# Prompt attention of a hybrid decoder step: half of the softmax normalisation moved from VectorE to GpSimd

## The chip, the cores and the metric

The kernel runs on one core of one Trainium2 chip. The metric is the time of one execution in device microseconds (us): the median of several runs. TensorE (PE in the profile) multiplies matrices, VectorE (DVE) and ScalarE (ACT) work elementwise, GpSimd (POOL) works elementwise and issues DMAs of its own, SyncE (SP) issues DMAs. The engines run side by side, each in the order of its own program, and are tied together by semaphores: an instruction of one counts a semaphore up, a wait on another engine stops until the count is reached.

## What is computed

One layer of a decoder for a prompt of 1024 tokens and for 32 decode tokens: a joint projection, gated linear attention beside sparse softmax attention, an output projection, and a mixture of experts. The change lies in the sparse attention of the prompt. There are 8 query heads in 2 key heads (4 query heads each) of 64 columns. For each query only the 256 best keys of an indexer stay visible:

```python
s = jnp.einsum('btngd,btsnd->btngs', qg, k_sel) * DSA_HEAD_DIM ** -0.5
s = jnp.where(valid[:, :, None, None, :], s, -jnp.inf)
p = jax.nn.softmax(s, axis=-1)
o = jnp.einsum('btngs,btsnd->btngd', p, v_sel)
```

The kernel computes the scores against all keys up to the query's tile, adds a mask (0 or a huge number), takes the exponential with the row's sum, multiplies each row with the inverse of its sum, and multiplies with the values.

## The kernel before, in words

The prompt attention works on **units**. A unit is one query tile of 128 tokens (i), one query head of a key head (g) and one key head (n): a row block of 128 x 128(i+1) probabilities in f32. There are 64 units in 8 groups of 8 (`units`, line 542). A group holds a tile pair (7,0), (6,1), (5,2) or (4,3), twice over, for two query heads of each key head. The first four units of a group belong to the longer tile (slot 0), the last four to the shorter one (slot 1). Within a group n alternates: even units are of the first key head, odd units of the second. Two buffers `prob` take turns from group to group.

Each unit passes through four engines:

- TensorE, `score_pair(u)` (line 1299): scores of units u and u+1 into PSUM. From the second pair on it waits until VectorE has emptied the banks (semaphore `s_row_min`, counted by line 2427).
- VectorE, `mask_and_min(u)` (line 2415, its instruction is line 2427): adds the mask, writes the unit to SBUF, and takes the row's extreme.
- ScalarE, `exponent(u)` (line 1882, its instruction is line 1887): the exponential in place, with the sum of the row.
- VectorE, `normalise(u)` (line 2430): the reciprocal of the sum (line 2435), then the unit times the reciprocal, in place (line 2436).

Then TensorE turns the probabilities, block by block of 128 keys (`turn(m)`, line 1334, instruction line 1343), ScalarE copies the turned block out of PSUM (`keep_turned`, line 1895), and TensorE multiplies it with the values (`weigh(m)`, line 1346, instruction line 1353). A group has 9 turns, 72 in all. The first turn of a slot waits for the four normalised units of that slot (`s_prob`).

The order on each engine is written out by hand. VectorE's loop (lines 2439 to 2448) is `mask_and_min(u + 2)`, `normalise(u)`, and for u from 6 to 13 one of the eight steps of a mask that was put off to here (`mask_step`, lines 2314 to 2337). TensorE first computes all four score pairs of group 0 (and parts of the decode attention among them), then goes through the turns in twos (lines 1371 to 1382): two turns, the score pair of the next group where one is due, then the two `weigh` of the turns before.

GpSimd's program (lines 754 to 900) takes no part in the prompt attention. Around it, it does this, in order: when the decode attention has released its buffers (semaphore `s_v_pages_used`, counted by line 1331) it issues 16 DMAs, five in each of three calls of `rep_rows` (lines 760 and 762) and one for `norm2` (line 858), which spread rows of modulation for the output projection; then it waits for `s_h2`, which is counted after the output projection has begun, copies four small tables (lines 862 to 865) and stores tiles of h2 (line 868).

Of the kernel before, what the change touches and what calls it, by code (L numbers as in the profile page):

```python
# [12 lines left out]
ALU = mybir.AluOpType  # L13
# [23 lines left out]
GQ = 4  # L37
# [21 lines left out]
def rows(i):  # L59

    return P if i < NT else NS
# [87 lines left out]
def hybrid_decoder_step(nc, place, a, a_out):  # L149
# [11 lines left out]
    with ExitStack() as ctx:  # L161
        def sb(name, shape, dt=F32):
            return ctx.enter_context(nc.sbuf_tensor(name, shape, dt))

        def sem(name):
            return ctx.enter_context(nc.semaphore(name))
# [3 lines left out]


        n_const = sum(w for _, w in place.values())
        const = sb("const", [P, n_const])

# [24 lines left out]
        def at(offset, *shape, r=P):  # L199
            n = int(np.prod(shape))  # L200
            assert offset + n <= END
            v = mem[0:r, offset:offset + n]
            if len(shape) == 1:
                return v
            names = "abcd"[:len(shape)]
            return v.rearrange(f"p ({' '.join(names)}) -> p {' '.join(names)}",
                               **{names[i]: shape[i] for i in range(1, len(shape))})
# [229 lines left out]
        a_sum = sb("a_sum", [P, NT, 8])  # L437
        a_inv = at(G + 10368, 2 * NT * GQ)
# [53 lines left out]
        s_qk = sem("s_qk")  # L492
        s_exp = sem("s_exp")
        s_prob = sem("s_prob")
        s_o_prompt = sem("s_o_prompt")
        s_turn_kept = sem("s_turn_kept")
        s_turned = sem("s_turned")
# [44 lines left out]
        units = [(k, slot, g, n) for k in range(len(groups)) for slot in range(2) for g in range(2) for n in range(2)]  # L542
        PER_GROUP = 2 * GQ
# [9 lines left out]
        def unit_of(u):  # L553

            k, slot, g, n = units[u]
            (hi, lo), half = groups[k]
            at_c = 0 if slot == 0 else P * (hi + 1)
            i = (hi, lo)[slot]
            return i, 2 * half + g, n, prob[k % 2][:, 2 * n + g, at_c:at_c + P * (i + 1)]
# [194 lines left out]
        def _(pool):  # L754
            own = Own(pool, s_own_pool)

            def rep_rows(dst, chunk, loaded):

                c = slice(chunk * D, (chunk + 1) * D)
                pool.dma_start(dst[:, 0, :], m_dram[0:1, c].to_broadcast([P, D])).then_inc(loaded, 16)  # L760
                for t in range(DT):
                    pool.dma_start(dst[t:NS:DT, 1, :], m_dram[1:1 + NSEQ, c]).then_inc(loaded, 16)
# [74 lines left out]
            for n in range(2):  # L837
                for g in range(GQ):
                    head = (n * GQ + g) * DT
# [16 lines left out]
            rep_rows(shift2, 3, s_rep2_loaded)  # L856
            rep_rows(gain2, 4, s_rep2_loaded)
            pool.dma_start(norm2, a["norm2_g"].to_broadcast([P, D])).then_inc(s_rep2_loaded, 16)


            pool.wait_ge(s_h2, 1)
# [44 lines left out]
        def _(pe):  # L906
            ident = K("ident")
            own = Own(pe, s_own_pe)
# [390 lines left out]
            def score_pair(u):  # L1299

                i, g, _, _ = unit_of(u)
                _, slot, second, _ = units[u]
                if u >= 2:
                    pe.wait_ge(s_row_min, u - 2 if slot == 1 and second else u)
                for s0 in range(0, P * (i + 1), 512):
                    w = min(512, P * (i + 1) - s0)
                    for n in range(2):
                        mm = pe.matmul(psum[:, score_bank(u + n) + s0 // 512, 0:w], dq_t[kv(n), g, cols(i)], dk_t[kv(n), s0:s0 + w],  # L1308
                                       start=True, stop=True)
                        if s0 + w == P * (i + 1):  # L1310
                            mm.then_inc(s_qk, 1)
# [22 lines left out]
            def turn(m):  # L1334

                k, slot, b = turns[m]
                if m >= 2:
                    pe.wait_ge(s_turn_kept, m - 1)
                if b == 0:
                    pe.wait_ge(s_prob, PER_GROUP * k + GQ * (slot + 1))  # L1340
                for q in range(GQ):
                    x = unit_of(PER_GROUP * k + GQ * slot + 2 * (q % 2) + q // 2)[3]
                    t = pe.transpose(psum[:, 4 + m % 2, q * P:(q + 1) * P], x[:, b * P:(b + 1) * P], ident)  # L1343
                t.then_inc(s_turned, 1)
# [26 lines left out]
            for first in range(0, len(turns), 2):  # L1371
                turn(first)
                turn(first + 1)
                if OUT_PART_AT in (first, first + 1):
                    out_products()
                for m in (first, first + 1):
                    k, step = turns[m][0], m % GROUP_BLOCKS
                    if step < PER_GROUP and step % 2 == 0 and k + 1 < len(groups):
                        score_pair(PER_GROUP * (k + 1) + step)
                if first >= 2:  # L1380
                    weigh(first - 2)
                    weigh(first - 1)
# [668 lines left out]
        def _(dve):  # L2051
            own = Own(dve, s_own_dve)
# [10 lines left out]
            for i in range(TILES):  # L2063
                dve.wait_ge(s_rstd, i // 3 + 1)
                x = x_in[i][0:rows(i), :]
# [31 lines left out]
            n = 0  # L2097
            for job, (i, s0, width) in enumerate(INDEX_JOBS):
                to = score[i][:, s0:s0 + width]
                for h in range(GQ):  # L2100
# [3 lines left out]
                    x, w = relu_out[:, h, 0:width], iw[:, i, h:h + 1]  # L2104
                    if h == 0:
                        k = dve.tensor_scalar(to, x, w, None, ALU.mult)  # L2106
                    else:
                        k = dve.scalar_tensor_tensor(to, x, w, to, ALU.mult, ALU.add)
# [238 lines left out]
            for c in range(TILES):  # L2347
# [37 lines left out]
                else:  # L2385
                    dve.wait_ge(s_o, TILES)
                    for q, bank in enumerate((2, 3, 4, 7)):
                        s2 = state_in[:, 2 * q:2 * q + 2, :, :].rearrange("p b j v -> p (b j v)")
                        n = own.did(dve.tensor_tensor(s2, s2, psum[:, bank, :], ALU.add))
# [40 lines left out]
            def normalise(u):  # L2430

                i, g, n, x = unit_of(u)
                head = 2 * g + n
                dve.wait_ge(s_exp, u + 1)
                own.wait(own.did(dve.reciprocal(a_inv[:, u:u + 1], a_sum[:, i, head:head + 1])))
                dve.tensor_scalar(x, x, a_inv[:, u:u + 1], None, ALU.mult).then_inc(s_prob, 1)  # L2436

            late_mask_step = {first + step: (j, step) for j, first in LATE_MASKS for step in range(MASK_STEPS)}
            mask_and_min(0)
# [1 line left out]
            for u in range(len(units)):  # L2441
                if u + 2 == PER_GROUP:
                    dve.wait_ge(s_act_steps, O_SAMP_KEPT)
                if u + 2 < len(units):
                    mask_and_min(u + 2)
                normalise(u)
                if u in late_mask_step:
                    mask_step(*late_mask_step[u])
# [169 lines left out]
            for j in range(STEPS):  # L2618
                u = j % 2
# [59 lines left out]
```

## Time and profile before

| | |
|---|---|
| median of 3 runs | 1129.43 us (1126.35 to 1132.58) |
| profiled execution, its own time | 1127.88 us |
| span of the profiled execution | 1126.1 us |
| TensorE busy | 1039.5 us, 92% of the span |
| VectorE busy | 609.4 us, 54% |
| ScalarE busy | 420.3 us, 37% |
| GpSimd busy | 121.5 us, 11% |
| mean granted TensorE clock | 0.973 of full speed |

The span goes from the first to the last instruction of the execution; its own time is 1.8 us longer. A busy TensorE is one that has matmuls under way, and is not to be read as a TensorE at its peak. The prompt attention lies between about 480 and 619 us of the span.

### The profile page before, as it was taken

What the parts mean: (1) busy time and instruction counts of PE and PEld (TensorE: products, weight loads), DVE (VectorE), ACT (ScalarE), POOL (GpSimd) and SP (SyncE); (2) the same over time, 40 slices, a digit from 0 to 9 for tenths busy, and PEclk for the clock granted to TensorE, in tenths of its full rate; (3) what the DMA queues carried; (4) which work ended last, traced back from release to release, by engine and by line L of the source; (5) the groups of instructions that cost most, each with busy time, mean ns of one, the idle gap of its engine ahead of it and who ended that gap; (6) DMA issues with size and microseconds to landing.
All of it is one profiled execution on the core that took longest, in us unless ns stands there. A gap on an engine that the chain in (4) does not pass through costs nothing. (4 is left out here: it accounts for less than half of the span.)

```text
span 1126.1 us, 15112 instructions
## 1 busy us (share of the span) xinstructions
PE 1039.5 (92%) x4912; PEld 483.5 (43%) x4912; DVE 609.4 (54%) x1344; ACT 420.3 (37%) x956; POOL 121.5 (11%) x196
## 2 busy tenths in 40 slices
PE   4899989999999998978999999988999999999945
PEld 1464433344454544644555444444333333333312
DVE  2600799999899999757774433343122232232246
ACT  5421752640586532656876222221111111111113
POOL 0302000000000022330000000011011111111042
PEclk9999999999999999889999999988899999999988
DMA  8704516530500031653000121157579596578248
GB/s 337 250 7 99 225 38 262 198 107 0 112 1 1 1 104 52 187 167 76 1 1 24 61 75 58 55 220 308 196 279 379 191 407 229 181 274 318 87 167 332
DMA packets 72566, 170.83 MB, mean 152 GB/s; under 512 B 26568, under 2 KB 43064, under 8 KB 62122
## 3 DMA queue, kind: packets, MB, share of 16 engines
q1 hardware_dynamic: 57996, 122.79, 30.9%
q0 software_dynamic: 14496, 47.12, 11.6%
q8 instruction: 39, 0.64, 0.2%
q14 instruction: 35, 0.28, 0.1%
HBM read 237.20 MB, written 23.91 MB: 232 GB/s over the span
## 5 line engine op out<-in xcount | busy, mean ns | idle before, releaser
L1514 PE MATMUL psum<-mem 128*64 128x512 f32 x768 | 172.3, 602 | 4.3 <-DMA mem<-in_w_exp_up 3.2
L1010 PE MATMUL psum<-mem 128*128 128x512 f32 (+1 forms) x384 | 147.8, 541 | 1.4 <-DVE mem L2082 0.8
L1030 PE MATMUL psum<-mem 128*128 128x512 f32 x320 | 140.7, 595 | 0.0
L1403 PE MATMUL psum<-mem 128*128 128x512 f32 x256 | 113.1, 595 | 0.6 <-issue 0.6
L1010 PEld LDWEIGHTS psum<-mem 128*128 128x128 f32 x384 | 71.6, 190 | 69.0 <-issue 58.9
L1514 PEld LDWEIGHTS psum<-mem 128*64 128x64 f32 x768 | 53.8, 138 | 104.6 <-issue 100.7
L1030 PEld LDWEIGHTS psum<-mem 128*128 128x128 f32 x320 | 59.9, 190 | 77.6 <-issue 76.3
L1538 PE MATMUL psum<-mem 128*64 128x512 f32 x384 | 87.6, 598 | 2.4 <-DVE mem L2615 2.4
L2623 DVE TENSOR_TENSOR mem<-psum,mem 128x256 f32<-128x256 f32 x24 | 10.2, 425 | 144.1 <-ACT mem L2022 144.1
L2178 DVE TENSOR_SCALAR_CACHE_REDUCE marks<-mem,top_try_low 128x384 uint16<-128x384 uint16 (+2 forms) x96 | 84.5, 942 | 0.6
L2613 DVE SCALAR_TENSOR_TENSOR mem<-psum,mem 128x1024 f32<-128x1024 f32 x24 | 30.8, 1284 | 90.8 <-PE psum L1538 90.8
L2178 DVE TENSOR_SCALAR_CACHE_REDUCE marks<-mem,top_try 128x384 bf16<-128x384 bf16 (+2 forms) x90 | 79.2, 942 | 0.5
L1403 PEld LDWEIGHTS psum<-mem 128*128 128x128 f32 x256 | 47.4, 190 | 57.0 <-issue 57.0
L2022 ACT ACTIVATE mem<-psum 128x256 f32<-128x256 f32 x24 | 9.2, 384 | 164.0 <-PE psum L1514 164.0
L2427 DVE CUSTOM_DVE_ANT_0 mem<-psum,mem 128x1024 f32<-128x1024 f32 (+7 forms) x64 | 48.1, 753 | 35.2 <-PE psum L1308 35.2
L1887 ACT ACTIVATE mem<-mem,a_min 128x1024 f32<-128x1024 f32 (+7 forms) x64 | 49.4, 775 | 23.6 <-DVE a_min L2427 23.6
L1308 PE MATMUL psum<-mem 64*128 64x512 f32 (+3 forms) x192 | 42.7, 553 | 13.1 <-DVE a_min L2427 11.5
L2473 DVE TENSOR_TENSOR mem<-psum,mem 128x512 f32<-128x512 f32 (+1 forms) x18 | 12.4, 688 | 63.2 <-PE psum L1403 63.1
L1538 PEld LDWEIGHTS psum<-mem 128*64 128x64 f32 x384 | 25.7, 136 | 46.7 <-issue 44.0
L1895 ACT ACTIVATE mem<-psum 128x512 f32<-128x512 f32 x72 | 38.9, 593 | 11.2 <-PE psum L1343 11.0
L1343 PE MATMUL psum<-const,mem 128*128 128x128 f32 x288 | 39.5, 280 | 2.8 <-DVE mem L2436 2.8
L2106 DVE TENSOR_SCALAR mem<-mem,iw 128x512 f32<-128x512 f32 (+3 forms) x10 | 4.4, 436 | 67.1 <-ACT mem L1685 67.1
(409 smaller groups left out, 1421.4 us busy)
## 6 DMA issues: line engine op xcount, KB each, us to landing
mem<-in_w_exp_gate SPq DMA_DIRECT2D x48, 1024.0 KB
mem<-in_w_exp_up SPq DMA_DIRECT2D x48, 1024.0 KB
mem<-in_w_exp_down SPq DMA_DIRECT2D x48, 1024.0 KB
mem<-in_w_ada SPq DMA_DIRECT2D x24, 1024.0 KB, 15.1
y_of_slot<-mem POOLq DMA_DIRECT2D x24, 512.0 KB, 4.3
mem<-in_x_prompt SPq DMA_DIRECT2D x16, 512.0 KB, 5.3
mem<-in_w_in SPq DMA_DIRECT2D x3, 2048.0 KB, 7.7
h_rows<-mem POOLq DMA_DIRECT2D x8, 512.0 KB, 2.9
```

What stands on the lines that cost most here:

```text
L1010: mm = pe.matmul(bank[0:rows(i), 0:width], h_t[:, k, cols(i)], w[:, k, 0:width], start=(k == 0), stop=(k == KT - 1))
L1030: mm = pe.matmul(bank[:, 0:n_t], w[:, k, c0:c0 + P], h_t[:, k, t0:t0 + n_t], start=(k == 0), stop=(k == KT - 1))
L1308: mm = pe.matmul(psum[:, score_bank(u + n) + s0 // 512, 0:w], dq_t[kv(n), g, cols(i)], dk_t[kv(n), s0:s0 + w], start=True, stop=True)
L1343: t = pe.transpose(psum[:, 4 + m % 2, q * P:(q + 1) * P], x[:, b * P:(b + 1) * P], ident)
L1403: mm = pe.matmul(psum[0:r, 2 * (p % 2) + c, :], mix_t[:, k, cols(i)], w_out[:, k, c * 512:(c + 1) * 512], start=(k == 0), stop=(k == KT - 1))
L1514: mm = pe.matmul(psum[half_rows(half), 2 + u, :].rearrange("p (n f) -> p n f", n=2), x_slot_t[:, u, k, half_rows(half)], gate_up_w[2 * u + ...
L1538: mm = pe.matmul(psum[half_rows(half), 6 + c, :], hid_t[:, u, m, half_rows(half)], down_w[2 * u + half][:, m, c * 512:(c + 1) * 512], star ...
L1887: act.activation(x, x, ACT.Exp, scale=-1.0, bias=a_min[:, i, head:head + 1], accum_out=a_sum[:, i, head:head + 1]).then_inc(s_exp, 1)
L1895: act.activation(prob_t[m % 4], psum[:, 4 + m % 2, :], copy).then_inc(s_turn_kept, 1)
L2178: dve.tensor_scalar(marks[0:r, j % 2, 0:width].bitcast(values[j].dtype), values[j], cuts[0:r, j:j + 1], None, ALU.is_ge, ALU.add, accum_ou ...
L2427: dve.tensor_tensor_reduce(x, banks, score[i], 1.0, 3 * BIG, ALU.add, ALU.min, a_min[:, i, head:head + 1]).then_inc(s_row_min, 1)
L2613: own.wait(own.did(dve.scalar_tensor_tensor(halves_of(y_rows[:, u, :]), psum[:, 6:8, :], weight_of[:, 0, j:j + 1], halves_of(gate_m[:, 0, ...
```

## The change

The normalisation of the odd units (second key head) is split between two engines. VectorE computes the reciprocal and counts a new semaphore, `s_inv`; GpSimd waits for it, multiplies the unit in place with the reciprocal, and counts a second new semaphore, `s_prob_pool`. Even units stay as they were. The first turn of a slot waits on TensorE for both semaphores, each for half of the old count. On GpSimd the loop over the 32 odd units stands behind the 16 DMA issues and before the wait for `s_h2`.

```diff
             pool.dma_start(norm2, a["norm2_g"].to_broadcast([P, D])).then_inc(s_rep2_loaded, 16)
+
+            for u in range(1, len(units), 2):
+                x = unit_of(u)[3]
+                pool.wait_ge(s_inv, u // 2 + 1)
+                pool.tensor_scalar(x, x, a_inv[:, u:u + 1], None, ALU.mult).then_inc(s_prob_pool, 1)
...
                 if b == 0:
-                    pe.wait_ge(s_prob, PER_GROUP * k + GQ * (slot + 1))
+                    pe.wait_ge(s_prob, (PER_GROUP * k + GQ * (slot + 1)) // 2)
+                    pe.wait_ge(s_prob_pool, (PER_GROUP * k + GQ * (slot + 1)) // 2)
...
                 dve.wait_ge(s_exp, u + 1)
-                own.wait(own.did(dve.reciprocal(a_inv[:, u:u + 1], a_sum[:, i, head:head + 1])))
-                dve.tensor_scalar(x, x, a_inv[:, u:u + 1], None, ALU.mult).then_inc(s_prob, 1)
+                if n == 1:
+                    dve.reciprocal(a_inv[:, u:u + 1], a_sum[:, i, head:head + 1]).then_inc(s_inv, 1)
+                else:
+                    own.wait(own.did(dve.reciprocal(a_inv[:, u:u + 1], a_sum[:, i, head:head + 1])))
+                    dve.tensor_scalar(x, x, a_inv[:, u:u + 1], None, ALU.mult).then_inc(s_prob, 1)
```

## Rows read from the trace of the kernel before

**Rows 1.** Engines by stretch: us, busy us (instructions) of each engine, TensorE clock, DMA share, GB/s.

```profile
508.00:619.00 111.00, 102.71 (x728) 58.75 (x728) 74.27 (x223) 81.12 (x189) 0.00 (x0) 1.00 0.10 23
```

**Rows 2.** TensorE's groups by line, 508 to 619 us: busy, mean ns | idle before, releaser.

```profile
L1308 PE MATMUL psum<-mem 64*128 64x512 f32 (+3 forms) x152 | 30.7, 507 | 9.1 <-DVE a_min L2427 9.1
```

**Rows 3.** TensorE in order of time: start us, us, instruction, idle before and its releaser.

```profile
493.08 1.06 PE L1343 MATMUL psum<-const,mem 128*128 128x128 f32 x8 [2.42 <-DVE mem L2436]
...
501.12 3.65 PE L1308 MATMUL psum<-mem 64*128 64x512 f32 x8 [2.38 <-DVE a_min L2427]
...
513.10 0.63 PE L1343 MATMUL psum<-const,mem 128*128 128x128 f32 x4 [0.38 <-DVE mem L2436]
515.41 1.77 PE L1308 MATMUL psum<-mem 64*128 64x512 f32 x8 [1.69 <-DVE a_min L2427]
```

**Rows 4.** VectorE, then TensorE in order of time, a later score pair (521 to 525 us).

```profile
521.57 1.09 DVE L2427 CUSTOM_DVE_ANT_0 mem<-psum,mem 128x896 f32<-128x896 f32 x1 [1.46 <-PE psum L1308]
...
522.78 0.69 DVE L2436 TENSOR_SCALAR mem<-mem 128x896 f32<-128x896 f32 x1
523.38 1.08 DVE L2427 CUSTOM_DVE_ANT_0 mem<-psum,mem 128x896 f32<-128x896 f32 x1
...
524.53 0.70 PE L1308 MATMUL psum<-mem 64*128 64x256 f32 x4 [0.95 <-DVE a_min L2427]
```

**Rows 5.** GpSimd in order of time: the DMA issues ahead of the prompt attention, and earlier ones.

```profile
243.44 2.00 POOL L808 DMA_DIRECT2D adaln_rows<-mem  x4 [35.21 <-ACT mem L1596]
245.42 0.55 POOL L810 MEMSET mem<- 128x512 f32 x1
...
490.38 0.53 POOL L760 DMA_DIRECT2D mem<-adaln_rows  x1 [24.02 <-PE psum L1331]
...
498.58 0.54 POOL L858 DMA_DIRECT2D mem<-in_norm_g  x1
```

**Rows 6.** VectorE's multiplications of line 2436 alone, 480 to 619 us, summed.

```profile
sum 139.00, DVE 33.33; mean DVE 16.67
```

**Rows 7.** GpSimd's groups by line, shapes apart: busy, mean ns | idle before.

```profile
L778 POOL TENSOR_TENSOR mem<-const,iw 32x64 f32<-32x64 f32 x2 | 0.5, 284 | 0.1
...
L863 POOL CAST mem<-const 128x128 f16<-128x128 f32 x1 | 0.3, 289 | 0.0
...
L865 POOL CAST mem<-const 128x9 f16<-128x9 f32 x1 | 0.2, 190 | 0.0
```

**Rows 8.** VectorE in order of time, 508 to 513 us: three normalisations and a mask step.

```profile
508.21 0.75 DVE L2436 TENSOR_SCALAR mem<-mem 128x1024 f32<-128x1024 f32 x1
508.88 0.55 DVE L2329 TENSOR_SCALAR marks<-mem,top_cut 128x640 f16<-128x640 f32 x1
...
509.74 0.75 DVE L2436 TENSOR_SCALAR mem<-mem 128x1024 f32<-128x1024 f32 x1
...
512.20 0.75 DVE L2436 TENSOR_SCALAR mem<-mem 128x1024 f32<-128x1024 f32 x1
```

**Rows 9.** Both engines in time at 438 us; line 840 on GpSimd (min/median/max ns).

```profile
438.28 0.73 DVE L2337 TENSOR_SCALAR mem<-marks 128x1024 f32<-128x1024 f16 x1
...
438.41 0.67 POOL L840 COPY mem<-mem 64x32 f32<-64x32 f32 x1
...
L840 POOL COPY mem<-mem x8: 202/218/666, 438.1 to 440.2; 64x32 f32<-64x32 f32 x8
```

**Rows 10.** TensorE by stretch: us, busy us, clock, DMA share, GB/s; in time, a long idle.

```profile
491.00:498.00 7.00, 4.92 (x19) 0.76 0.93 326
...
1094.00:1100.00 6.00, 4.50 (x7) 0.63 1.01 385
...
1095.50 5.14 PE L1561 MATMUL psum<-mem,const 128*128 128x512 f32 x8 [12.32 <-DMA mem<-y_of_slot,slot_i]
```

**Rows 11.** VectorE and TensorE around the first turn of group 3.

```profile
543.32 0.16 DVE L2435 RECIPROCAL mem<-a_sum 128x1 f32<-128x1 f32 x1
...
545.42 1.09 PE L1343 MATMUL psum<-const,mem 128*128 128x128 f32 x8
```

More of the change, by code:

```diff
@@ L494, in hybrid_decoder_step @@
         s_prob = sem("s_prob")
+        s_prob_pool = sem("s_prob_of_second_key_head")
+        s_inv = sem("s_inverse_sums")
         s_o_prompt = sem("s_o_prompt")
```

## The prediction

> **What bounds the kernel now.** I first took the engines by stretch [rows 1]: in the prompt attention from 508 to 619 us TensorE is busy 102.71 of 111 us, VectorE 74.27, and GpSimd not at all. The reader is to see that TensorE sets the pace and that VectorE, though a third idle, may still be late at single places. The groups by line show where [rows 2]: TensorE loses 9.1 us there ahead of score matmuls, all released by VectorE's mask instruction. So a gain from relieving VectorE lies in those 9.1 us and in two or three gaps before them.
>
> TensorE's order of time shows single gaps [rows 3]: 2.42 us before the first turn, ended by a normalisation; 2.38 us at 501.12, before the main stretch; then 0.38 us before the first turn of group 1, and 1.69 us before the next score pair. The last two fall where VectorE also does the eight steps of the late mask. A later gap is of another kind [rows 4]: VectorE stands idle for 1.46 us before the mask of unit 18, does it, normalises unit 16 (0.69 us), does the mask of unit 19, and TensorE starts 0.95 us late. The unit normalised inside that chain is even; the odd one follows the second mask.
>
> Last I read GpSimd in order of time [rows 5]: from 490.38 to 498.58 + 0.54 = 499.12 us it issues 16 DMAs without a pause. TensorE began the first turn at 493.08 [rows 3].
>
> **The change, part by part.** Removed from VectorE: 32 of the 64 multiplications. All 64 take 33.33 us [rows 6]; odd and even units have the same shapes in pairs, so half is 16.7 us. The 64 reciprocals stay. Off the path, most of it gives nothing: in a later score pair the odd multiplication stands after the mask that TensorE waits for, and VectorE then idles for its next scores, as at 521.57 [rows 4]. The cover of this zero is that idle time. The other groups have the same order of code. I take 0 for them.
>
> Added on GpSimd: 32 multiplications. None stands in the trace. The nearest rows have one input [rows 7]: the cast of 128 columns takes 289 ns, that of 9 columns 190 ns, so 99 / 119 = 0.83 ns a column on 183 ns; 1024 columns make an estimate of 1.03 us. Dearer is the two-input addition's neighbour, 284 ns for 64 columns, or 1.58 ns a column over the same 183 ns: 1.80 us. Cheaper than VectorE's own 0.75 us [rows 8] it will hardly be. A multiplication with one number per row has one tensor as input, so I take 1.03 us, from 0.75 to 1.80.
>
> Moved: the first turn now needs units 1 and 3 from GpSimd, and these stand in its program behind the 16 DMA issues. A memset behind four issues began at 245.42, just as the last of them was through (243.44 + 2.00) [rows 5]; compute does not pass them. So unit 1 starts at 499.12, unit 3 ends at 499.12 + 2 x 1.03 = 501.18. The hand-over from VectorE's multiplication to TensorE took 513.10 - (512.20 + 0.75) = 0.15 us [rows 3, 8]. The first turn starts at 501.33 instead of 493.08: **8.25 us later**. With 0.75 us it is 7.7, with 1.80 us 9.8. While it waits, everything behind it on TensorE waits: the second turn, then the score pair of units 8 and 9, hence VectorE's next mask, hence ScalarE's next exponential. All four score pairs of group 0 are already through, so no engine has work in reserve, and nothing is regained.
>
> The late mask stretch. The multiplications of units 9 (508.21) and 11 (512.20) leave VectorE there, each worth 0.67 us from its start to that of the next instruction (508.21 to 508.88 for the first) [rows 8]. If that went straight to the gaps of 1.69 and 0.38 us [rows 3], it would return 1.34 + 0.38 = 1.7 us. But the two engines hinder each other. A copy on GpSimd that usually takes 218 ns took 666 ns, from 438.41 to 439.08, while VectorE ran a multiplication from 438.28 to 439.01 [rows 9]. So unit 9 on GpSimd would wait for the mask step that moves up from 508.88 to 508.21, until 508.76, and end at 509.8; if VectorE in turn waits for GpSimd, unit 10, ready at 509.07 (0.67 us sooner than before), starts at 509.8 and loses what unit 9 gave. Worse, unit 11 may start behind another mask step, and the turn at 513.10 waits for it; for that I allow 0.5 us of loss, the length of the mask step shown. Bounds: -1.7 to +0.5 us; the rows show only one direction of the hindrance, so I take -0.4, between.
>
> The Trainium skill, "SBUF — State Buffer", § SBUF: two separate sides, says that GpSimd and a fast VectorE operation take one pair of ports exclusively, whichever starts first, for the whole instruction. With it this stretch would return nothing, and the sum would be 8.25; the trace agrees for GpSimd's copy (666 against 218 ns, [rows 9]), and no run here shows VectorE waiting.
>
> The clock. The granted clock has two levels, 1.2 and 2.4 GHz. From 491 to 498 us it averages 0.76 [rows 10], so about 2 x 0.24 x 7 = 3.4 us pass at the lower level, after a gap of 2.42. After an idle of 12.32 us, near to the 10.7 us (2.42 + 8.25) expected here, the stretch from 1094 to 1100 has 2 x 0.37 x 6 = 4.4 us at the lower level, 1.5 of them before work resumes: 2.9 us of slowed work. Half of the difference is the cost: from -1.7 (no low stretch) to +0.5 (all 4.4 slowed). I take 0.
>
> Later turns. The tightest is the first of group 3: unit 27's reciprocal begins at 543.32, ends at 543.48, GpSimd takes 0.15 + 0.93 us for 896 columns, to 544.6; TensorE gets there in the pair that starts at 545.42 [rows 11]. Zero; at 1.80 us for 1024 still in time. The cover is 0.8 us, then 1:1. The second wait on TensorE, 16 times, is hidden the same way; only the first shows. What waits behind the loop on GpSimd (four tables and the stores of h2) needs `s_h2`, which comes after the attention. SP's queue is passed by nothing, and no DMA is added.
>
> **Sum:** 8.25 - 0.4 + 0 = +7.85 us on the profiled execution's 1127.88: 1135.7. That execution lies 1.55 us below the median of 1129.43, so for a median I say **1137 us**. Everything later hangs on the end of the attention, DMA loads of the experts too, so the shift reaches the end.
>
> **Rivals.** *Dear GpSimd:* the two-input price and waiting both ways. First turn +9.8, late mask +0.8 (unit 10 starts at 508.76 + 1.80 = 510.56 instead of 509.74), some 0.1 us in each of seven groups, clock +0.5: about +12, 1141. For it: the hindrance is on record [rows 9]. Against: one tensor input only.
>
> *VectorE's relief decides:* the place is TensorE's gaps before score matmuls, 9.1 us [rows 2] and 2.38 [rows 3]. Should all 11.5 us go, the sum is 8.25 - 11.5 = -3.2, 1126 for the median; it decides once the gaps shrink by over 8.25 us. Against: the even multiplication stays inside the chain, and VectorE is idle before it [rows 4].
>
> *The wait does not take place:* GpSimd multiplies beside its DMA issues. Then only the late mask counts, -1.7 to +0.5: 1128 to 1130. Against: the memset at 245.42 [rows 5].
>
> **How the numbers follow.** Forecast 0.79, dear GpSimd 0.12, relief 0.04, no wait 0.05. A measurement here can tell about 0.5%, or 5.6 us, from no change. With its kindest bounds (7.7 - 1.7 - 1.7 = 4.3 us) the forecast stays below that; I give this 0.09 of its 0.79. Slower: 0.70 + 0.12 = 0.82; same: 0.09 + 0.05 = 0.14; faster: 0.04. The range runs from the kindest bounds, 1129.43 + 4.3 = 1133.7, less about 1.7 of the 3 us by which the shown runs scatter, 1132, to dear GpSimd with the same scatter, 1144. Relief and no wait are left out.
>
> **What would show it.** In the profile after: GpSimd's first multiplication at about 499 us, 1.0 us long; TensorE idle some 10.7 us before its first turn, released by GpSimd; gaps like the 0.95 us unchanged; the late mask's gaps within 0.5 us of before; VectorE 16 to 17 us less busy. I am wrong if GpSimd's first multiplication starts before 499, if the end of the attention moves by under 5 us, or if gaps in later groups change by over 2 us in sum.

## The result and the profile after

The changed kernel takes 1145.81 us in the median of four runs (1143.85 to 1147.38); the kernel before, in four runs beside it and earlier, 1127.89 (1126.35 to 1132.58). The ratio is 1.0157, 95% interval 1.0138 to 1.0177: slower by 17.9 us. The forecast was slower by 7.85 us, and its range ended at 1144. The profiled execution has a span of 1145.3 us, 19.2 more than before.

The profile page's first part, busy time and share by engine:

```profile
PE 1050.7 (92%) x4912; PEld 489.9 (43%) x4912; DVE 595.1 (52%) x1312; ACT 420.6 (37%) x956; POOL 181.1 (16%) x228
```

VectorE gave up 609.4 - 595.1 = 14.3 us, GpSimd took on 181.1 - 121.5 = 59.6 us for the same work. GpSimd in order of time shows the place where this hurts; line 865 is its multiplication in the changed kernel:

```profile
492.12 0.54 POOL L762 DMA_DIRECT2D mem<-adaln_rows  x1 [25.52 <-PE psum L1338]
...
500.00 0.54 POOL L860 DMA_DIRECT2D mem<-in_norm_g  x1
500.62 2.85 POOL L865 TENSOR_SCALAR mem<-mem 128x1024 f32<-128x1024 f32 x1
...
522.62 3.07 POOL L865 TENSOR_SCALAR mem<-mem 128x1024 f32<-128x1024 f32 x1 [6.39 <-DVE mem L2444]
...
526.26 3.40 POOL L865 TENSOR_SCALAR mem<-mem 128x1024 f32<-128x1024 f32 x1 [0.57 <-DVE mem L2444]
...
536.89 0.60 POOL L865 TENSOR_SCALAR mem<-mem 128x128 f32<-128x128 f32 x1 [6.41 <-DVE mem L2444]
```

The first multiplication does start behind the 16 DMA issues [rows 5], but a unit of 1024 columns takes 2.85 us, not 1.03. TensorE in order of time, to be set beside [rows 3, 4 and 11] (line 1351 turns, 1315 computes scores, 1361 weighs, 1411 is the output projection; line numbers move with each edit):

```profile
481.95 1.99 PE L1315 MATMUL psum<-mem 64*128 64x512 f32 x8 [1.48 <-ACT mem L1856]
...
506.44 1.94 PE L1351 MATMUL psum<-const,mem 128*128 128x128 f32 x8 [14.05 <-POOL mem L865]
508.31 3.79 PE L1315 MATMUL psum<-mem 64*128 64x512 f32 x8
...
515.51 3.61 PE L1315 MATMUL psum<-mem 64*128 64x512 f32 x8 [2.38 <-DVE a_min L2435]
...
529.81 1.08 PE L1351 MATMUL psum<-const,mem 128*128 128x128 f32 x4 [2.75 <-POOL mem L865]
530.82 3.36 PE L1315 MATMUL psum<-mem 64*128 64x512 f32 x8
534.11 1.94 PE L1361 MATMUL psum<-mem 128*64 128x256 f32 x8
...
541.77 0.70 PE L1315 MATMUL psum<-mem 64*128 64x256 f32 x4 [0.95 <-DVE a_min L2435]
...
563.73 0.63 PE L1351 MATMUL psum<-const,mem 128*128 128x128 f32 x4 [0.42 <-POOL mem L865]
...
638.03 12.25 PE L1411 MATMUL psum<-mem 128*128 128x512 f32 x28 [0.64 <-issue]
```

Here TensorE stands idle 14.05 us before the first turn, where it had been idle 2.42; it waits 2.75 us for unit 11 at the first turn of group 1, where it had waited 0.38 for VectorE; and it has a new wait of 0.42 us at the first turn of group 3. (The last row ends where the stretch shown ends.) The gap of 0.95 us has stayed to the digit.

I measure the attention in every trace from the first score matmul to the first matmul of the output projection, since that leaves out how an execution came to its start. In the kernel before, TensorE's order of time has these two ends:

```profile
480.22 1.99 PE L1308 MATMUL psum<-mem 64*128 64x512 f32 x8 [1.37 <-ACT mem L1848]
...
619.70 13.97 PE L1403 MATMUL psum<-mem 128*128 128x512 f32 x32 [0.64 <-issue]
```

That is 139.48 us before and 156.08 after: **+16.6 us**, all but 2.6 of the 19.2 by which the spans differ. Of the rest, 1.7 us lie ahead of the attention (first score matmul at 481.95, not 480.22), where no work was changed, and 0.9 behind it.

Set against the first score matmul, the delay grows like this: +11.6 us at the first turn (506.44 - 481.95 = 24.49, before 493.08 - 480.22 = 12.86); +12.7 at the score pair of units 10 and 11; +15.0 at the first turn of group 1; +13.7 at the score pair behind it; then +15.5 two pairs later (541.77), and +16.6 at the end.

### The profile page after: what moved, and what is told of

It is laid out like the page before. It is cut to its first block and busy times, and to the rows that moved or that the text cites. A ratio compares the mean times of both kernels' runs of the same rounds, so it can differ in the third digit from the quotient of the medians.

```text
span 1145.3 us, 15112 instructions
## 1 busy us (share of the span) xinstructions
PE 1050.7 (92%) x4912; PEld 489.9 (43%) x4912; DVE 595.1 (52%) x1312; ACT 420.6 (37%) x956; POOL 181.1 (16%) x228
## 5 line engine op out<-in xcount | busy, mean ns | idle before, releaser
L1522 PEld LDWEIGHTS psum<-mem 128*64 128x64 f32 x768 | 53.9, 138 | 103.9 <-issue 100.0
L865 POOL TENSOR_SCALAR mem<-mem 128x1024 f32<-128x1024 f32 (+7 forms) x32 | 58.4, 1831 | 70.1 <-DVE mem L2444 70.1
L1351 PEld LDWEIGHTS psum<-const,mem 128*128 128x128 f32 x288 | 31.8, 144 | 33.3 <-issue 31.0
L884 POOL DMA_INDIRECT mem<-h_rows,ids_i x24 | 23.4, 973 | 141.5 <-PE psum L1510 129.1
## 6 DMA issues: line engine op xcount, KB each, us to landing
y_of_slot<-mem POOLq DMA_DIRECT2D x24, 512.0 KB, 4.2
mem<-in_x_prompt SPq DMA_DIRECT2D x16, 512.0 KB, 4.3
h_rows<-mem POOLq DMA_DIRECT2D x8, 512.0 KB, 2.9
```

Of the source, the lines that this page charges most:

```text
L865: pool.tensor_scalar(x, x, a_inv[:, u:u + 1], None, ALU.mult).then_inc(s_prob_pool, 1)
L1522: mm = pe.matmul(psum[half_rows(half), 2 + u, :].rearrange("p (n f) -> p n f", n=2), x_slot_t[:, u, k, half_rows(half)], gate_up_w[2 * u + ...
```

## The experiments

Two theories stood against each other from the start. Theory 1: the loss is the place in GpSimd's queue and the price of a GpSimd multiplication, with the clock and unit 11 behind. Theory 2: it comes from GpSimd and VectorE hindering each other all along. A third, that the DMA issues slow what follows them, was to be told apart too. The table holds all runs but the measurement behind the last store, which is told first; "attention" is the length defined above, against 139.48 in the kernel before, and the ratio is to the kernel before.

The attention is that of one profiled execution, the ratio that of 4 to 12 executions. They differ, as TensorE's clock is not low at the same places in each execution. The two runs that start with group 2 leave groups 0 and 1 as they are in the kernel before; still the score pair of units 10 and 11 took 3.65 us in the kernel before (granted clock 0.53 from 501.1 to 504.7) and 1.99 us in the run with the odd units from group 2 on (1.00 from 502.6 to 504.6). So a difference of under 2 us in the attention is not to be put down to an edit without its rows.

| run | attention, us | ratio (95% interval) |
|---|---|---|
| the change | +16.6 | 1.0157 (1.0138 to 1.0177) |
| group 0 on VectorE | +2.7 | 1.0036 (1.0020 to 1.0052) |
| units 1 and 3 ahead of the DMAs | +7.6 | 1.0054 (1.0037 to 1.0071) |
| half width | +9.2 | 1.0105 (1.0087 to 1.0123) |
| two-input form | +10.6 | 1.0128 (1.0089 to 1.0167) |
| odd units from group 2 | +1.0 | 1.0022 (1.0006 to 1.0038) |
| even units from group 2 | -5.5 | 0.9971 (0.9955 to 0.9987) |
| masks in pairs, no GpSimd | -9.6 | 0.9931 (0.9909 to 0.9954) |

**The price by itself.** Behind the last store of the kernel before, GpSimd does single instructions, first with VectorE at rest, then beside it:

```diff
+            pool.wait_ge(s_yout, 16 * TILES)
...
+            for _ in range(2):
+                step(pool.tensor_copy(p1, p0))
+                step(pool.tensor_scalar(p1, p0, 1.0, None, ALU.mult))
+                step(pool.tensor_scalar(p1, p0, rstd[:, 0:1], None, ALU.mult))
+                step(pool.tensor_scalar(p0, p0, rstd[:, 0:1], None, ALU.mult))
+                step(pool.tensor_tensor(p1, p0, p0, ALU.mult))
+                step(pool.tensor_scalar(p1[:, 0:512], p0[:, 0:512], rstd[:, 0:1], None, ALU.mult))
+            for _ in range(4):
+                step(pool.tensor_scalar(p1, p0, rstd[:, 0:1], None, ALU.mult))
...
+            dve.wait_ge(s_probe_pool, 12)
+            for m in range(12):
+                dve.tensor_scalar(probe[:, 2, :], probe[:, 2, :], 1.0, None, ALU.mult).then_inc(s_probe_dve, 1)
+                dve.wait_ge(s_probe_dve, m + 1)
```

> The kernel before with a measurement behind its last store, the rest unchanged: twice over on GpSimd a copy of 1024 columns, a multiplication with a constant, one with a number per row, the same in place, a two-input multiplication, and 512 columns with a number per row, all while VectorE rests; then four more with a number per row while VectorE does twelve fast multiplications of its own. Theory 1: with VectorE resting, 1024 columns with a number per row take 2.85 us and 512 take 1.56, in place or not; the copy is near 1.0 us. Theory 2: in the rest they take 1.0 to 1.2 us and only beside VectorE about 2.9. Beside VectorE: if each holds the other off for a whole instruction, a VectorE multiplication that usually takes 0.75 us takes up to 2.9 us; if they share, both grow by some tenths.

Both engines in order of time in that run (one execution, used for its instructions alone), the first round and the part beside VectorE:

```profile
1126.29 1.03 POOL L914 COPY mem<-mem 128x1024 f32<-128x1024 f32 x1 [18.42 <-DMA out_y_prompt<-mem]
1127.42 2.79 POOL L915 TENSOR_SCALAR mem<-mem 128x1024 f32<-128x1024 f32 x1
1130.31 2.84 POOL L916 TENSOR_SCALAR mem<-mem,rstd 128x1024 f32<-128x1024 f32 x1
1133.24 2.85 POOL L917 TENSOR_SCALAR mem<-mem,rstd 128x1024 f32<-128x1024 f32 x1
1136.17 1.89 POOL L918 TENSOR_TENSOR mem<-mem 128x1024 f32<-128x1024 f32 x1
1138.16 1.56 POOL L919 TENSOR_SCALAR mem<-mem,rstd 128x512 f32<-128x512 f32 x1
...
1153.23 13.98 DVE L2674 TENSOR_SCALAR mem<-mem 128x1024 f32<-128x1024 f32 x12 [29.75 <-POOL mem L919]
1153.29 14.81 POOL L921 TENSOR_SCALAR mem<-mem,rstd 128x1024 f32<-128x1024 f32 x4
```

And single instructions of that last part (min/median/max ns):

```profile
L2674 DVE TENSOR_SCALAR mem<-mem x12: 693/1399/1489, 1153.2 to 1166.5; 128x1024 f32<-128x1024 f32 x12
...
L921 POOL TENSOR_SCALAR mem<-mem,rstd x4: 3585/3586/3772, 1153.3 to 1164.5; 128x1024 f32<-128x1024 f32 x4
```

The copy costs what the forecast read out of the casts [rows 7], 1.03 us, and the two-input form nearly what it read out of line 778, 1.89 against 1.80 (that row is a two-input multiplication, where the forecast speaks of an addition). The multiplication with a number costs 2.84 us with VectorE at rest, in place or not, and 2.79 with a constant. From 512 to 1024 columns it is (2.84 - 1.56) / 512 = 2.5 ns a column. Theory 2 as the source of the price is out, and so is the third theory. Side by side, both engines are slowed: GpSimd's multiplication grows from 2.84 to 3.59 us, and of VectorE's twelve seven take 1.40 to 1.49 us and five 0.69. One after the other the sixteen would take 4 x 2.84 + 12 x 0.69 = 19.6 us; side by side they are through in 14.9, and VectorE never waits for a whole GpSimd multiplication of this form.

**Group 0 back on VectorE.** GpSimd's loop begins with unit 9, and TensorE's two counts follow the list:

```diff
+        on_pool = [u for u in range(len(units)) if u % 2 == 1 and u >= 8]
...
-            for u in range(1, len(units), 2):
+            for m, u in enumerate(on_pool):
                 x = unit_of(u)[3]
-                pool.wait_ge(s_inv, u // 2 + 1)
+                pool.wait_ge(s_inv, m + 1)
...
-                if n == 1:
+                if u in on_pool:
```

> All of group 0 is normalised by VectorE again, the odd units of groups 1 to 7 by GpSimd, so the first turn waits for nothing on GpSimd. Theory 1 (the 16 DMA issues ahead of unit 1, and a GpSimd multiplication that costs 2.85 us at 1024 columns, set the loss of the first turn; the rest is unit 11 and the clock): the 11.6 us of the first turn and about 1 us of slow clock behind it go, turn 9 stays about 2.3 us late with 1.3 us given back after it, and the first turns of groups 3 and 5 0.4 us each: about +3 to +5 us against the kernel before, 13 to 15 us less than the change. Theory 2 (the loss comes from GpSimd and VectorE hindering each other all along the attention): group 0 matters little, over +10 us remain.

TensorE in order of time in that run:

```profile
494.65 1.06 PE L1355 MATMUL psum<-const,mem 128*128 128x128 f32 x8 [2.41 <-DVE mem L2451]
...
516.38 0.90 PE L1355 MATMUL psum<-const,mem 128*128 128x128 f32 x4 [2.75 <-POOL mem L866]
517.21 3.15 PE L1316 MATMUL psum<-mem 64*128 64x512 f32 x8
```

The gap of 2.42 us is back, and +16.6 becomes +2.7 us: 13.9 us were the first group's. Unit 11 still holds the first turn of group 1 for 2.75 us. The attention came out a little below the +3 to +5 that was expected; by the ratio, +4.1 us, it lies inside.

**Units 1 and 3 ahead of the DMA issues.**

```diff
+            for u in (1, 3):
+                x = unit_of(u)[3]
+                pool.wait_ge(s_inv, u // 2 + 1)
+                pool.tensor_scalar(x, x, a_inv[:, u:u + 1], None, ALU.mult).then_inc(s_prob_pool, 1)
             pool.wait_ge(s_mix_g, TILES)
...
-            for u in range(1, len(units), 2):
+            for u in range(5, len(units), 2):
```

> As the change, but GpSimd multiplies units 1 and 3 ahead of its 16 DMA issues instead of behind them. Theory 1: unit 1 can start about 0.2 us after its reciprocal, unit 3 ends two multiplications of 2.85 us later, so the first turn starts 2 to 3.5 us later than in the kernel before instead of 11.6, and the whole comes to +7 to +10 us, about 9 us less than the change. Theory 3 (the DMA issues slow the multiplications behind them, which alone would cost about 1 us): the two multiplications shorten to about 1 us each and the first turn comes less than 1 us late.

GpSimd, then TensorE in order of time in that run:

```profile
490.80 5.68 POOL L857 TENSOR_SCALAR mem<-mem 128x1024 f32<-128x1024 f32 x2 [23.73 <-DVE mem L2448]
...
496.62 1.94 PE L1355 MATMUL psum<-const,mem 128*128 128x128 f32 x8 [5.23 <-POOL mem L857]
```

No DMA issue stands ahead, and two units still take 5.68 us; the wait at the first turn falls from 14.05 to 5.23 us, and the attention by 9.0 us. So the place in the queue is worth about 8.8 us, the rest of that gap is price.

**Half the width.** The right half of each odd unit stays without its inverse sum, so this kernel only tells times:

```diff
                 x = unit_of(u)[3]
+                x = x[:, 0:x.shape[1] // 2]
```

> As the change, but GpSimd multiplies only the left half of the columns of each odd unit; the right half stays without its inverse sum. Theory 1 (price per column, 2.5 ns): a unit of 1024 columns takes 1.56 us instead of 2.85; the first turn comes 2.6 us sooner than in the change, turn 9 some 1.7 us sooner on top, the waits of 0.4 us at groups 3 and 5 go: about +11 to +13 us against the kernel before. Theory 2 (hindrance by VectorE) or a fixed cost: the multiplications shorten by much less than half and the sum stays over +15 us.

TensorE's wait at the first turn is 11.55 us, 2.5 less; at the first turn of group 1 it is 1.16 instead of 2.75, and the waits at groups 3 and 5 are gone. The attention loses 7.4 us against the change. The price per column holds. The attention fell lower than the +11 to +13 us expected, as the next score pair ran at full clock (8 matmuls in 1.77 us, in the change 3.36); by the ratio, +11.8 us, it lies inside.

**The two-input form.** The same result from GpSimd's cheaper instruction:

```diff
-                pool.tensor_scalar(x, x, a_inv[:, u:u + 1], None, ALU.mult).then_inc(s_prob_pool, 1)
+                pool.tensor_tensor(x, x, a_inv[:, u:u + 1].to_broadcast([P, x.shape[1]]), ALU.mult).then_inc(s_prob_pool, 1)
```

> As the change, but GpSimd multiplies each odd unit by the two-input instruction, whose second input is the inverse sum repeated along the row; the result is the same. Alone that instruction took 1.89 us at 1024 columns in the measurement behind the last store, the one with a number per row 2.84. Theory 1 (the price of the instruction is what the forecast missed): units 1 and 3 end 1.9 us sooner, unit 11 about 1 us sooner, the waits of 0.4 us at the first turns of groups 3 and 5 go: the attention from its first score matmul to the output projection becomes 12 to 13.5 us longer than in the kernel before instead of 16.6. Rival (beside VectorE the two-input form is hindered as much more as it is cheaper alone, since it reads twice): within 1 us of the change.

The first turn waits 12.17 us, 1.9 less, as worked out, and the waits at the first turns of groups 3 and 5 are gone. Its units in the attention take 1.68 us at 896 columns, in the change 2.59. But unit 11 gained next to nothing: the wait at the first turn of group 1 is 2.56 us instead of 2.75. GpSimd's units 9 and 11 and what VectorE did beside them:

```profile
518.69 2.12 POOL L865 TENSOR_TENSOR mem<-mem 128x1024 f32<-128x1024 f32 x1 [4.97 <-DVE mem L2444]
519.52 1.84 DVE L2447 TENSOR_SCALAR mem<-mem 128x1024 f32<-128x1024 f32 x1
523.11 2.46 POOL L865 TENSOR_TENSOR mem<-mem 128x1024 f32<-128x1024 f32 x1 [2.29 <-DVE mem L2444]
524.13 1.52 DVE L2447 TENSOR_SCALAR mem<-mem 128x128 f32<-128x128 f32 x1
```

GpSimd is quicker than in the change (3.07 and 3.40 us there), but VectorE's two multiplications are slower: 1.84 and 1.52 us, in the change 1.06 and 0.74, in the kernel before 0.75 and 0.29. The first of them delays the reciprocal of unit 11 by 0.8 us. The attention is 6.0 us shorter than in the change, more than the 3 to 4.6 expected, but some 2.4 us of that is the clock: the first two score pairs of group 1 took 3.05 and 1.99 us instead of 3.79 and 3.61 (granted clock in the second 1.00, in the change 0.53). By the ratio the two kernels are not told apart, their intervals overlap. So the rival of equal hindrance is out for the wait at the first turn, where VectorE rests, and near the truth at unit 11.

**Odd against even units.** From group 2 on, away from the queue and the late mask, either the odd or the even units go to GpSimd; the edit is that of group 0 with another list:

```diff
+        on_pool = [u for u in range(len(units)) if u % 2 == 1 and u >= 16]
...
+        on_pool = [u for u in range(len(units)) if u % 2 == 0 and u >= 16]
```

> Units 0 to 15 are normalised by VectorE as before, from group 2 on the odd units by GpSimd. Theory 1 (the odd multiplication stands behind the mask that TensorE waits for, so taking it off VectorE gives nothing): TensorE's gaps before score matmuls stay as they are, the first turns of groups 3 and 5 wait about 0.4 us each for GpSimd: 0 to +1.5 us against the kernel before. Rival (VectorE's relief decides): the gaps shrink, -3 us or more.

> The mirror of the run before: from group 2 on the even units by GpSimd, the odd ones by VectorE. Theory 1 (the even multiplication stands between the two masks, inside the chain that TensorE waits for): each gap of 0.15 to 0.95 us shrinks by up to the even multiplication that left it, those of groups 3 to 7 together 5 to 6 us at most 3 to 5 us faster than the run before if GpSimd does not hinder VectorE's masks. Rival (the gaps are set by the masks or by TensorE's own matmuls): within 1 us of the run before.

TensorE's score matmuls by line from 500 to 620 us, idle time behind the last bar, first odd, then even:

```profile
L1316 PE MATMUL psum<-mem 64*128 64x512 f32 (+3 forms) x160 | 34.3, 534 | 11.4 <-DVE a_min L2439 11.4
```

```profile
L1316 PE MATMUL psum<-mem 64*128 64x512 f32 (+3 forms) x160 | 34.2, 532 | 6.6 <-DVE a_min L2439 6.6
```

With the odd units gone from VectorE the gaps stay (9.1 in [rows 2] and 2.38 in [rows 3] make 11.5); with the even units gone, 4.8 us of them go. The first turns of groups 3 and 5 do not wait for GpSimd either. The two runs differ by 6.5 us in the attention and by 5.7 us in the ratio, more than the 3 to 5 expected. So it is not how much VectorE is relieved of, but of which: same number, same shapes, opposite result.

**Masks in pairs.** If the even multiplication is the one inside the chain, VectorE can take it out without help:

```diff
-                if u + 2 < len(units):
+                if u % 2 == 0 and u + 2 < len(units):
                     mask_and_min(u + 2)
+                    mask_and_min(u + 3)
                 normalise(u)
```

> The kernel before, nothing on GpSimd; VectorE does the masks of both units of a score pair first and then both normalisations, instead of mask, normalisation, mask, normalisation. Theory 1: the even multiplication leaves the chain without any work for GpSimd; most of the gaps of 0.15 to 0.95 us in the later groups and part of those at the late mask go: 3 to 7 us faster than the kernel before. Rival: the gaps stay, because ScalarE's exponential or the transposes then come late: within 1 us.

The same group of rows in that run, and two of the later gaps, that had been 0.95 and 0.62 us:

```profile
L1308 PE MATMUL psum<-mem 64*128 64x512 f32 (+3 forms) x158 | 32.2, 510 | 1.6 <-DVE a_min L2427 1.6
```

```profile
518.50 0.70 PE L1308 MATMUL psum<-mem 64*128 64x256 f32 x4 [0.16 <-DVE a_min L2427]
...
529.85 1.77 PE L1308 MATMUL psum<-mem 64*128 64x512 f32 x8 [0.16 <-DVE a_min L2427]
```

From 11.5 to about 3.1 us of gaps (1.6 and one of 1.53 at 499.08, just ahead of the stretch). At 0.9931 this kernel beats both others, with no instruction moved to another engine. The attention gained 9.6 us, the kernel some 8, more than the 3 to 7 expected; 1.7 of the 9.6 us are the clock, as the score pair of units 10 and 11 ran at 1.00 here (1.99 us) and at 0.53 in the kernel before (3.65 us). The order has a price too: the first turn of group 1 waits 1.32 us for VectorE, where it had waited 0.38.

## Why the prediction was right and wrong

**The queue: right.** GpSimd's compute did not pass its DMA issues; unit 1 began 0.08 us behind the last of them, and putting two units ahead of them gave back 8.8 us of wait.

**The price: wrong, and this is the step that failed.** The forecast took 1.03 us for 1024 columns from the casts, "from 0.75 to 1.80", on the ground that a multiplication with one number per row has one tensor as input. It takes 2.84, beyond the dear end, and the number of inputs is no guide: the two-input form is the cheaper one, 1.89. At the first turn this accounts for the miss: 8.25 + 2 x (2.84 - 1.03) = 11.87 us, less 0.32 because the 16 issues took 8.42 instead of 8.74 us, plus the 0.08: 11.63, as measured. The Trainium skill, "GPSIMD Engine Reference", § 4.1 Engine selection, calls one-input work on GpSimd roughly line-rate. The copy here (1.03 us) fits that, the multiplication with a number (2.84) does not, and the measurement decides.

**The late mask: wrong in size and sign.** Forecast -0.4, bounds -1.7 to +0.5; measured +2.3 up to the first turn of group 1, less 1.3 given back behind it, so +1.0. Unit 11 took 3.40 us. Its price, not the hindrance, is the larger part: 2.84 at rest, 0.56 more beside VectorE. VectorE's relief was there but small: from the mask of unit 10 to that of unit 15 it took 9.57 us, before 10.26. The 1.3 us do not show it: with the turn 2.3 us later, VectorE would have been through with the masks in time even 0.7 us later.

The rule of the ports, from the Trainium skill, "SBUF — State Buffer", § SBUF: two separate sides, was held against this stretch. VectorE in order of time in the changed kernel speaks against a hold for the whole instruction:

```profile
523.44 1.06 DVE L2447 TENSOR_SCALAR mem<-mem 128x1024 f32<-128x1024 f32 x1
```

It begins and ends inside GpSimd's instruction of 522.62 to 525.69 and is 0.31 us longer than before [rows 8]. In this form the engines hinder each other by sharing, as in the measurement behind the last store. Beside the two-input form VectorE's multiplications lasted until GpSimd's were through (519.52 to 521.36 and 524.13 to 525.65, GpSimd's to 520.81 and 525.57), which fits the rule. Why the two forms differ is not shown.

**The clock: taken as 0; in the profiled execution it cost some 2.9 us.** About 1.0 at the start, where the first turn also ran at the lower level (1.94 us for eight transposes instead of 1.06; granted clock 0.50 from 506.4 to 512.0): twice the bound of +0.5. And 1.8 us at 530.82, which the forecast did not have at all: behind the 2.75 us wait for unit 11, eight score matmuls took 3.36 us instead of 1.77 and the eight behind them 1.94 instead of 1.08 (granted clock 0.51 from 529.8 to 536.0), less a gap of 0.55 that went. With half the width the wait was 1.16 us and the matmuls behind it took 1.77. That this second loss follows from the wait, and so from the price, is likely but not shown, for in the run with the odd units from group 2 on the same score pair was as slow behind short gaps:

```profile
512.97 0.63 PE L1355 MATMUL psum<-const,mem 128*128 128x128 f32 x4 [0.39 <-DVE mem L2451]
515.29 3.36 PE L1316 MATMUL psum<-mem 64*128 64x512 f32 x8 [1.68 <-DVE a_min L2439]
```

**Later gaps: right.** From group 2 on they stayed within 0.06 us, but for the one of 0.55 that closed, and the odd/even pair of runs shows the reason that the forecast gave. Of the later turns it said that 1.80 us would still be in time; at 2.84 the first turns of groups 3 and 5 waited 0.42 and 0.35 us, which cost 0.6 and 0.5 us with the transposes that each wait parted.

**The sum.** 11.6 at the first turn, 1.0 for the clock behind it, 1.0 for the late mask, 1.8 for the clock at 530.82, 0.6 and 0.5 at the first turns of groups 3 and 5: 16.5 of the 16.6 us. The first is for the larger part the queue, which the forecast had; the price enters the first, the third and the last two.

**The rival "dear GpSimd"** (+12) named the right direction, but its price was that of the two-input instruction; the run in that form gave +10.6 us in the attention and +14.4 by the ratio. The rival of VectorE's relief failed for the odd units. The even ones, from group 2 on, gave back 4.8 us of gaps, short of the 8.25 that the rival needed to decide.

**The signs.** GpSimd's first multiplication at about 499 us (500.62) and the unchanged 0.95 us came true. Its length (2.85 us, not 1.0), the idle time before the first turn (14.05, not 10.7), the late mask's gaps (2.75 and none, where 0.38 and 1.69 had been) and VectorE's relief (14.3 us, not 16 to 17) did not; VectorE's 32 remaining multiplications took 18.5 us, where half of [rows 6] is 16.7. None of the three conditions named for being wrong came true, and none of them asked for the price on which the sum rested.

Open: why GpSimd needs 2.5 ns a column for this instruction, and whether the second loss of clock came from the wait.

## What to carry to other kernels

Work taken off an engine is worth only what stood between two of its results that another engine waits for: look at the order inside the chain before moving anything, because reordering two instructions on the same engine (0.9931) may do what moving half of them to another could not (1.0157). A step moved to another engine inherits that engine's queue, here 16 DMA issues. And the price of an instruction on GpSimd is not that of its neighbours with the same number of inputs: measure it in the kernel's own shape first, and beside the engine that it will run beside: the other form that gives the same result was cheaper alone, and slowed VectorE more.

## What was not expected of the hardware

On GpSimd, multiplying 128 x 1024 f32 by a number (2.79 us for a constant, 2.84 for one per row) is dearer than multiplying it by a tensor (1.89 us, both inputs the same tile), and nearly three times as dear as copying it (1.03 us). A fast VectorE multiplication and one of these on GpSimd run at the same time and slow each other: seven of twelve on VectorE took 1.40 to 1.49 us, the other five 0.69, and those on GpSimd 3.59 instead of 2.84. Beside GpSimd's two-input form VectorE's lasted until GpSimd's were through, 1.52 us for 128 columns that had taken 0.29.
